# Gates of tile 1 placed beside the second half of the output chain of tile 0, in a decoder block on eight cores

## The diff under test

The first loop of stream y now has the gates of tiles 3 and 2 alone. The gates and `Y` of tile 0 follow (`first[:16]`); then the gate input of tile 1 is loaded, the transposes `oT` of tile 1 are planned, and the 8 gate steps of tile 1 are mixed, by their costs, with the `W` and `h2T` steps of tile 0 (`first[16:]`). The `ff1_ld` 4 to 7 are planned behind all that. The loads of the gate input and the waits on it follow the new order 3, 2, 0, 1; `ff1_ld` 4 to 7 and `h2_ld` now wait for the last gate of tile 1 in place of that of tile 0. The two buffers `tg`, into which the sigmoids are written, are numbered in the new order. No matmul, activation or transfer is added or removed.

```diff
         if j:
             P.on("act", 1000, "sg_st", j, oc)
-            if oc == 7:
-                P.on("pool", 0, "ho_ld", j - 1)
+            if oc == 7 and j > 1:
+                P.on("pool", 0, "ho_ld", {3: 2, 2: 0}[j])
...
-    for j in (3, 2, 1):
+    for j in (3, 2):
         for oc in range(8):
             ps.append((3.5, lambda j=j, oc=oc: gate(j, oc)))
-            if oc % 2:
+            if oc % 2 or j == 2:
                 ps.append((0.0, loads.pop(0)))
     ps += ot_steps(0)
     first = post_steps(0)
-    tail = ot_steps(1) + first[16:]
-    for i in range(4):
-        tail.insert(6 + 3 * i, (0.0, pool_now("ff1_ld", 4 + i)))
-    ps += first[:16] + tail
+    ps += first[:16]
+    ps.append((0.0, lambda: P.on("pool", 0, "ho_ld", 1)))
+    ps += ot_steps(1)
+    ps += mixed([(3.5, lambda oc=oc: gate(1, oc)) for oc in range(8)], first[16:])
+    ps += [(0.0, pool_now("ff1_ld", 4 + i)) for i in range(4)]
     ps.append((0.0, lambda: P.on("pool", 0, "h2_ld", 0)))
...
-            return 24 + 8 * j + oc if load else 8 * (3 - j) + oc
+            return 24 + 8 * j + oc if load else {3: 0, 2: 8, 0: 16, 1: 24}[j] + oc
...
                     if kc >= 4:
-                        pool.wait_ge(*done("gate", 0, 7, 1))
+                        pool.wait_ge(*done("gate", 1, 7, 1))
...
                     if j != 3:
-                        pool.wait_ge(*done("gate", j + 1, 7, 1))
+                        pool.wait_ge(*done("gate", {2: 3, 0: 2, 1: 0}[j], 7, 1))
...
                     pool.wait_ge(*done("H2_st", j, 3))
-                    pool.wait_ge(*done("gate", 0, 7, 1))
+                    pool.wait_ge(*done("gate", 1, 7, 1))
```

More of the change, by code:

```diff
@@ L1088, in tg_no @@
         def tg_no(j, oc, load=False):
-            return 24 + 8 * j + oc if load else 8 * (3 - j) + oc
+            return 24 + 8 * j + oc if load else {3: 0, 2: 8, 0: 16, 1: 24}[j] + oc
         def tg_freed(eng, no):
             m = no - NTG
-            if 0 <= m < 24:
+            if 0 <= m < 16:
                 eng.wait_ge(*done("sg_st", 3 - m // 8, m % 8))
-            elif m >= 24:
+            elif 16 <= m < 24:
+                eng.wait_ge(*done("Y_ev", 0, m - 16, 1))
+            elif 24 <= m < 32:
+                eng.wait_ge(*done("sg_st", 1, m - 24))
+            elif m >= 32:
                 eng.wait_ge(*done("Y_ev", *divmod(m - 24, 8), 1))
```

## What the kernel has to compute

```python
h = rms_norm(x, ln_pre_mix[l])
z = jnp.einsum('bsd,de->bse', h, w_in[l]) + b_in[l]      # ends in ga_logit, gb_logit, 1024 columns each
...
merged = jax.nn.sigmoid(ga_logit) * y_mla + jax.nn.sigmoid(gb_logit) * y_fox
mix_out = jnp.einsum('bsd,de->bse', merged, w_out[l])
x = x + rms_norm(mix_out, ln_post_mix[l])
h2 = rms_norm(x, ln_pre_mlp[l])
u = jnp.einsum('bsd,df->bsf', h2, w_ff1[l])
m = jnp.einsum('bsf,fd->bsd', jnp.square(jax.nn.relu(u)), w_ff2[l])
x = x + rms_norm(m, ln_post_mlp[l])
```

## Where the time went without the edit

| | us |
|---|---|
| time, median of 3 runs | 2055.61 (2051.5 to 2066.45) |
| profiled execution, its own time | 2061.21 |
| span of its slowest core (core 1) | 2059.7 |
| spans of the eight cores | 2033.5 to 2059.7 |
| PE busy | 1909.2 (93%) |
| ACT busy | 1292.2 (63%) |
| DVE busy | 778.9 (38%) |
| POOL busy | 467.4 (23%) |

### Profiler output for the unedited kernel

The page is one execution under the profiler, slowest core; times in us unless marked ns, Lnnn a source line. Parts: engine busy times, 40 slices in busy tenths (PEclk is TensorE's granted clock), DMA queues, the critical chain, the costliest instruction groups (busy, mean ns, idle before and its releaser), DMA issues.

```text
span 2059.7 us, 50954 instructions; the slowest of 8 cores (2033.5 to 2059.7 us)
## 1 busy us (share of the span) xinstructions
PE 1909.2 (93%) x18534; PEld 1115.4 (54%) x18534; DVE 778.9 (38%) x1610; ACT 1292.2 (63%) x1832; POOL 467.4 (23%) x566
## 2 busy tenths in 40 slices
PE   4778988899999999999988999899999999999998
PEld 2444655566666666655555555545555554444443
DVE  5666666554555553300000114134422546211101
ACT  4445655677888888989979998835766752111221
POOL 9211111211011110100000012155535544121221
PEclk9999999999999999999999999899999999999999
DMA  6796876677745555566575338655656554554201
GB/s 159 209 219 166 185 189 162 146 189 182 197 133 157 166 155 145 136 175 171 155 192 172 91 88 199 167 160 159 167 146 173 151 151 150 197 187 141 82 1 62
DMA packets 143595, 320.99 MB, mean 156 GB/s; under 512 B 29852, under 2 KB 77879, under 8 KB 139128
## 3 DMA queue, kind: packets, MB, share of 16 engines
q1 hardware_dynamic: 115970, 221.19, 38.8%
q0 software_dynamic: 22720, 83.33, 17.0%
q10 hardware_dynamic: 4662, 13.22, 1.7%
HBM read 256.60 MB, written 99.29 MB: 173 GB/s over the span
## 4 chain that ended last, share of the span: by engine, by line
PE 75%; ACT 9%; DMA 6%; issue 4%; DVE 4%; POOL 1%; SPq 1%; ACTq 0%; DVEq 0%; POOLq 0%
PE yb L1120 24%; PE sp L1258 18%; PE oa L1281 10%; ACT PT L1543 7%; PE sp L1330 5%; PE sp L1120 4%; PE oa L1330 3%; PE yb L1330 3%; DMA KTf<-kfst_k 2%; PE yb L1304 2%; PE oa L1120 1%; PE yb L1147 1%; DMA SG<-tg 1%; DMA KTm<-kust 1%; DMA xo_t<-xo 1%
## 5 line engine op out<-in xcount | busy, mean ns | idle before, releaser
L1543 ACT ACTIVATE PT<-sp 128x1024 bf16<-128x1024 f32 x960 | 940.5, 1022 | 225.1 <-PE sp L1258 208.1
L1258 PE MATMUL sp<-QQ,KT 96*128 96x512 bf16 (+12 forms) x3328 | 641.4, 302 | 45.7 <-ACT PT L1543 30.9
L1281 PEld LDWEIGHTS oa<-VV,PT 128*128 128x128 bf16 x7680 | 360.1, 98 | 188.3 <-issue 13.0
L1281 PE MATMUL oa<-VV,PT 128*128 128x65 bf16 x7680 | 395.9, 195 | 2.9 <-issue 2.9
L1258 PEld LDWEIGHTS sp<-QQ,KT 96*128 96x128 bf16 (+1 forms) x3328 | 235.3, 98 | 178.9 <-issue 82.9
L1120 PE MATMUL yb<-h2T,wG 128*128 128x512 bf16 x800 | 207.3, 383 | 1.1 <-DMA h2T<-HOS 0.7
L1924 POOL COPY hTo<-hT 128x256 bf16<-128x256 bf16 x64 | 56.0, 894 | 360.3 <-DVE hT L1404 310.2
L1543 ACT ACTIVATE PD<-sp 128x512 bf16<-128x512 f32 (+3 forms) x256 | 94.0, 444 | 35.8 <-PE sp L1263 32.8
L1746 DVE RECIPROCAL rd<-oa 128x4 f32<-128x4 f32 x64 | 11.5, 180 | 275.7 <-PE oa L1281 275.2
L1120 PE MATMUL yb<-wfv,hT 128*128 128x512 bf16 x424 | 110.4, 395 | 4.4 <-DVE kust L1404 1.4
L1120 PE MATMUL yb<-hT,wfk 128*128 128x512 bf16 x376 | 94.5, 392 | 14.5 <-ACT kfst_k L1398 8.6
(11 more groups left out here) (352 smaller groups left out, 2574.4 us busy)
## 6 DMA issues: line engine op xcount, KB each, us to landing
xt<-xb SPq DMA_DIRECT2D x64, 512.0 KB, 5.6
VV<-Vm SPq DMA_DIRECT2D x40, 520.0 KB, 5.0
VV<-Vf SPq DMA_DIRECT2D x40, 520.0 KB, 5.5
KT<-KTm SPq DMA_DIRECT2D x80, 256.0 KB
KT<-KTf SPq DMA_DIRECT2D x80, 256.0 KB
SG<-tg ACTq DMA_DIRECT2D x24, 512.0 KB, 3.7
tg<-SG POOLq DMA_DIRECT2D x24, 512.0 KB, 4.9
KT<-KR SPq DMA_DIRECT2D x80, 128.0 KB
```

The lines of the kernel that those rows point to most:

```text
L1258: i = e.matmul(SP[sp][:, off:off + N], lhsT=KT[0:dk, n % NKV, (kb % 16) * 128:(kb % 16 + 1) * 128], rhs=QQ[0:dk, u % NQ, c0:c0 + N], start ...
L1281: i = e.matmul(OA[a][:, s * 65:(s + 1) * 65], lhsT=p128, rhs=VV[:, n // 2 % NVV, vo:vo + 65], start=new, stop=(last and blocks == 1))
L1543: i = e.activation(out=dst, in_=src, func=AF.Exp, scale=float(96 ** -0.5) if pr < 4 else 0.125)
```

## Expected

The prediction took TensorE to set the pace behind tile 0's chain, so time saved ahead moves the end nearly one for one. Its terms, -15 - 3 + 7 = -11 us, gave 2045 us, range 2028 to 2062 us.

## Timing with the edit

New time over old: 1.0161, so slower.

The changed kernel takes 2093.12 us (median of 4 runs, 2090.81 to 2098.3); the kernel before, run beside it, 2061.03 us (4 runs). The ratio is 1.0161, 95% interval 1.0106 to 1.0216: slower by 1.6%.

The account below looks back on a forecast made before the run.

Parts of the forecast that it names:

- TensorE sets the pace behind the chain, so time lost or saved ahead of it moves the end: From 1364 to 1690 us TensorE is busy 316.61 of 326 us; time saved ahead moves the end nearly one for one.
- The chain's stretch wastes 20.6 us; 27.5 us of gate products will recover about 15: Tile 0's chain, 1240 to 1342 us: 10.6 us TensorE idle, about 10 low clock; 128 gate products recover about 15.
- 16 sigmoids move onto a busy ScalarE: In tile 0's chain, ScalarE, already busy 88.01 of 102 us, gets 16 sigmoids, so attention runs ahead less.
- The late weight loads lose 7 us: Behind tile 1's last gate: four 1 MB loads, some 35 us, make a new attention-alone stretch losing 7 us.
- The reload of the gate input between two tiles shrinks by 3 us: Between tiles 1 and 0, 1100 to 1150 us, TensorE idles 6.3 us; about 3 would be recovered.
- The way to the slower side: Chain as long as before, weight loads wholly behind it: 35 us near half clock, loss 17 against gain 3; about 2070 us.

## Looking back

### Why the prediction was wrong: the hole was not a lack of products, and the tables were missed

The prediction was 2045 us, faster by 11, with a chance of 0.13 for slower by over 1%; measured were 2093 us, a ratio of 1.016. The main cause of the slowdown is two new costs of about equal size in the stretch from tile 0's chain to the first FF1. First, ScalarE's tables are switched 16 more times, since the Tanh of the gates now stands between the Ln of the chain's norms: 14 to 17 us. Second, the last four of the FF1 weight loads, called the late loads here, were moved behind the last gate of tile 1, and the scheduler filled the wait that it modelled for them with attention: 14 to 17 us more than they had cost before.

This was found by taking each away. Without table switching means the gates of tile 1 by Exp in place of Tanh; late loads short means 128 of their 4096 columns, in the scheduler's plan and in the transfer. Times are from the first gate to the end of the last attention tile. Cores of high clock are those granted 0.90 or more from 1300 to 1350 us; with the late loads short these are all eight.

| us | late loads full, mean of eight cores | late loads full, cores of high clock | late loads short |
|---|---|---|---|
| before | 800.0 | 796.5 (5 cores) | 780.6 |
| changed, without table switching | 824.5 | 814.3 (3 cores) | 781.5 |
| changed | 830.0 | 828.2 (7 cores) | 798.7 |

On cores of high clock the loss is 828.2 - 796.5 = 31.7 us. If the late loads are taken away first, they account for (828.2 - 798.7) - (796.5 - 780.6) = 13.6 us and the table loads for 798.7 - 781.5 = 17.2. If the table loads go first, they account for 828.2 - 814.3 = 13.9 us and the late loads for (814.3 - 781.5) - (796.5 - 780.6) = 16.9. Either way 0.9 us is left for the placement itself (781.5 against 780.6). The means of all eight cores lose 30.0 us and split less evenly: 11.9 and 17.2 in the first order, 23.6 and 5.5 in the second, since five of the eight cores without table switching ran the attention-alone stretch at a low clock. So neither cost can be called the larger.

- "TensorE sets the pace behind the chain, so time lost or saved ahead of it moves the end": held. From the end of attention to the end of the program it took 366.6 us before and 366.8 after, means of eight cores, so none of the 30 us came back there.
- "The chain's stretch wastes 20.6 us; 27.5 us of gate products will recover about 15": this step failed first. The size of the hole was about right: with the late loads short, and nothing else changed, the kernel before loses 19.4 us of the stage. Half of the 20.6 us was a low clock read on the slowest core, though; five of the eight cores had a clock of 1.00 there and lose 15.9. And the hole came from those loads and the order that the scheduler made around them, not from a lack of products. Filled with gates, and with the loads moved on, the hole moved on too: from the first W to the first FF1 it took 108.4 us before and 193.3 after, and TensorE ran attention alone behind the last gate. Where neither late loads nor table loads stand in the way, the change gains nothing (781.5 against 780.6 us).
- "16 sigmoids move onto a busy ScalarE": counted as something that keeps attention from running ahead, but not with what they do to their neighbours, and the term was put at nothing in the sum. Their own time is 0.69 us each. The Ln of the chain's norms and these Tanh alternate, and each change loads a table, 1.28 us, in a stretch where ScalarE was busy 100 of 108 us. With Exp in place of Tanh in those gates the 16 loads were gone, and the ratio fell from 1.0161 to 1.0112, intervals overlapping; with the late loads short as well, from 0.9996 to 0.9904, clear of the noise.
- "The late weight loads lose 7 us": the mechanism was named, the size was not. The some 35 us of loading, for which no working was given, are near the 39.4 us that the slowest of these loads took at most, but the stretch that they brought lasted longer: on the slowest core the last was issued at 1304.0 us and attention ran alone until 1387.7. The scheduler had put 67 attention groups (a group is two score products and their PV) around the first Y products of tile 1, because it counted the loads as 2048 KB each, ahead of the gate values on one queue, where the trace lists 1024 KB. TensorE still ran some 34 of the groups ((1387.7 - 1343.4) / 1.30 us) after the weights were in, at a clock of 0.52. This is mainly order, not traffic: with the transfers cut short but the order kept, 5.5 us of the 31.3 came back.
- "The reload of the gate input between two tiles shrinks by 3 us": not seen by itself. It is within the 0.9 us of the placement, or within the 5.6 us that the new tile order 3, 2, 0, 1 cost in a run with the gates of tile 1 as one block ahead of tile 0's chain and the late loads in the chain as before.
- The way to the slower side was told as late loads behind the chain at half clock, 2070 us. Late loads are about half of the loss; the tables, which it did not name, are the other half. The half clock was on one core of eight in the profiled execution.

The low clock was there before the change, but it adds to the time, which is that of the slowest core. Before the change three of eight cores had it, 0.76 from 1300 to 1350 us, and took 804.0 to 808.4 us for the stage against 795.0 to 798.2 on the others, some 9 us. After it, seven cores were back at 1.00 from 1350 us on and took 828.2 us on average; the slowest took 842.2, some 14 us more. On that core TensorE idled 8.8 of 42 us, then was granted 0.52 on average in 46 us of attention alone (0.5 is 1.2 of 2.4 GHz), in which it was never idle. The Trainium skill, "TensorE: Matmul & The Clock Gate", section "HAM oscillation — how this bites in real kernels", describes such falls behind waits for DMA. The trace agrees for a first, short fall: behind a wait of 4.3 us for a transfer of keys the granted clock was 0.79 from 1322 to 1328 us, and 0.92 in the 6 us after. The lasting fall began at about 1339 us, 13 us behind the end of that wait, and the waits in between were of 0.9 us and less; why it came on this core and not on the seven others is not shown. So the low clock explains about 5 us of the slowest core's loss and none of the loss on the others.

Left open: why the new tile order costs 5.6 us in that run, and whether the gates beside the chain gain something that it takes back; how the 19.4 us of the kernel before divide between order and transfers; and what a plan with the true 1024 KB would give. None of these was tried.

### What to carry to other kernels

Before a free engine's hole is filled, find what made it: take the suspected transfer out of the old kernel first, in plan and in transfer, and see whether the hole closes without the filling; here it gave back 19.4 us. When work is interleaved on ScalarE, look at the table that each function needs: 8 Ln calls spread among 16 Tanh calls brought 16 table loads and cost 14 to 17 us in this one stretch. And where a scheduler fixes the order from a modelled load time, a load moved in its plan reorders everything behind it; compare the fixed order, not only the waits on the chip.

### What the runs showed of the hardware that was not expected

- In the changed kernel, on core 7 from 1196 to 1304 us, each of the 16 table loads takes 1.28 us and no more between its neighbours: the load starts 0.1 us or less behind the activation before it, and the next starts about 0.02 us after its end. Taking them away was worth 17.2 us from the first gate to the end of attention, with the late loads short, 1.07 us each.
- The same program gives two speeds from core to core in one execution: the changed kernel with tile 1's gates by Exp took, from first gate to end of attention, 813.6 to 814.8 us on three cores and 827.7 to 834.3 on five, with granted clocks of 0.90 to 0.93 on the three and 0.61 to 0.73 on the five between 1300 and 1350 us.
- A 512 KB load of gate values took 34.4 us to land in the stretch in which GpSimd issued four 1 MB weight loads, against a median of 6.3 of such loads from 1290 to 1410 us.
